# One gather of an 8 KB row a slot in place of two of 4 KB, in the expert lookup of an inference step

## The edit

The host joins the two tables into one of 16,384 rows of 8 KB, u in the first half of a row and v in the second. One indirect DMA a slot brings both into a ring of 7 buffers of 8 KB a partition (56 KB a partition, before 5 x 4 + 8 x 4 = 52 KB). A buffer is free when its v half has been used; before, the u buffers were free after the dot. The residual row x1 is loaded straight into the output buffer `ye`, after the output of the tile before has been stored, and the sum of a tile is built in `yacc`; the buffer `x1e` (4 KB) is gone. On ACT the diagonals of the pair of slots before are written ahead of the GELU of the next pair, and no longer behind it.

```diff
@@ -1072,7 +1072,7 @@
 
 
 SLOTS = [NSLOT] * NT + [NSLOT // 4]
-RU, RV_ = 5, 8
+RING = 7
 DIAGS = 4
 GRP = 2
 HELD = FRONT
@@ -1988,8 +1988,7 @@
         self.f = {n: m.sem("e_" + n) for n in names.split()}
         self.h2_in = [m.sem("e_h2_in0"), m.sem("e_h2_in1")]
         self.y_out = m.sem("e_y_out")
-        self.u_in = [m.sem(f"e_u_in{j}") for j in range(RU)]
-        self.v_in = [m.sem(f"e_v_in{j}") for j in range(RV_)]
+        self.uv_in = [m.sem(f"e_uv_in{j}") for j in range(RING)]
 
     def on_pe(self, c):
 
@@ -2047,12 +2046,9 @@
             elif n == 0:
                 pool.wait_ge(r["idx_ready"], t + 1)
             at = g["idx_s"][:, n:n + 1] if group(t) else idx[:, t % HELD, n:n + 1]
-            some(pool, f["dotted"], c - RU + 1)
-            pool.indirect_dma_start(out=g["ubuf"][:, c % RU, :], out_offset=None, in_=d["peer_u"][0],
-                                    in_offset=bass.IndirectOffsetOnAxis(ap=at, axis=0)).then_inc(self.u_in[c % RU], 16)
-            self.v_free(pool, c - RV_)
-            pool.indirect_dma_start(out=g["vbuf"][:, c % RV_, :], out_offset=None, in_=d["peer_v"][0],
-                                    in_offset=bass.IndirectOffsetOnAxis(ap=at, axis=0)).then_inc(self.v_in[c % RV_], 16)
+            self.v_free(pool, c - RING)
+            pool.indirect_dma_start(out=g["uvbuf"][:, c % RING, :], out_offset=None, in_=d["peer_uv"],
+                                    in_offset=bass.IndirectOffsetOnAxis(ap=at, axis=0)).then_inc(self.uv_in[c % RING], 16)
 
         def tiles():
             yield -1
@@ -2066,9 +2062,8 @@
             for t in range(NTILES):
                 end = number(t, SLOTS[t])
                 yield end + 4
-                some(pool, f["yw"], t)
-                some(pool, f["square"], t)
-                pool.dma_start(g["x1e"][:, :], g["x1_scratch"][t]).then_inc(f["x1e_in"], 16)
+                some(pool, self.y_out, 16 * t)
+                pool.dma_start(g["ye"][:, :], g["x1_scratch"][t]).then_inc(f["x1e_in"], 16)
                 if t == 0:
                     yield end + 15
                     pool.dma_start(g["fnorm"][:, :], d["final_norm"].partition_broadcast(P)).then_inc(f["fin_in"], 16)
@@ -2136,11 +2131,11 @@
                     rows = g["h2e"][:, t % 2, :]
                 act.activation(g["PS"][:, self.HBANK:self.HBANK + 2, :].rearrange("p b c -> p (b c)"), rows, ACT.Copy).then_inc(f["h2_psum"], 1)
             if n % GRP == GRP - 1:
+                if n >= GRP:
+                    diagonals(n // GRP - 1)
                 act.wait_ge(f["dotted"], number(t, lo + n) + 1)
                 of = slice(lo + n + 1 - GRP, lo + n + 1)
                 act.activation(g["acts"][:, of], g["dots"][:, of], ACT.Gelu).then_inc(f["gelu"], 1)
-                if n >= GRP:
-                    diagonals(n // GRP - 1)
 
         def flush():
             diagonals((hi - lo) // GRP - 1)
@@ -2148,7 +2143,7 @@
         def finish():
             yield 8
             act.wait_ge(f["x2"], fi + 1)
-            act.activation(g["x1e"][:, :], g["ye"][:, :], ACT.Square, accum_out=g["sse"][:, :]).then_inc(f["square"], 1)
+            act.activation(g["yacc"][:, :], g["ye"][:, :], ACT.Square, accum_out=g["sse"][:, :]).then_inc(f["square"], 1)
             yield 12
             act.wait_ge(f["mean"], fi + 1)
             act.activation(g["sse"][:, :], g["sse"][:, :], ACT.Sqrt).then_inc(f["root"], 1)
@@ -2169,11 +2164,11 @@
                 return
             at = self.on_pe(c)
             pe.wait_ge(f["diag"], at)
-            pe.wait_ge(self.v_in[c % RV_], 16 * (c // RV_ + 1))
+            pe.wait_ge(self.uv_in[c % RING], 16 * (c // RING + 1))
             if n == 0:
                 some(pe, f["taken"], t)
             for h in range(2):
-                last = pe.matmul(PS[:, h, :], g["diag"][:, (at - 1) % DIAGS, :], g["vbuf"][:, c % RV_, h * 512:(h + 1) * 512],
+                last = pe.matmul(PS[:, h, :], g["diag"][:, (at - 1) % DIAGS, :], g["uvbuf"][:, c % RING, D + h * 512:D + (h + 1) * 512],
                                  start=(n == 0), stop=(n == SLOTS[t] - 1))
             last.then_inc(f["v_used"], 1)
 
@@ -2198,13 +2193,13 @@
         def weighted(n, pair):
             c = number(t, n)
             dve.wait_ge(f["coef"], pair)
-            dve.wait_ge(self.v_in[c % RV_], 16 * (c // RV_ + 1))
+            dve.wait_ge(self.uv_in[c % RING], 16 * (c // RING + 1))
             some(dve, f["summed"], self.on_dve(c) - 1)
-            rows, by = g["vbuf"][:, c % RV_, :], g["coef"][:, n:n + 1]
+            rows, by = g["uvbuf"][:, c % RING, D:2 * D], g["coef"][:, n:n + 1]
             if any(on_dve(number(t, x)) for x in range(n)):
                 dve.scalar_tensor_tensor(g["yacc"][:, :], rows, by, g["yacc"][:, :], ALU.mult, ALU.add).then_inc(f["summed"], 1)
             else:
-                some(dve, f["taken"], t)
+                some(dve, f["square"], t)
                 dve.tensor_scalar(g["yacc"][:, :], rows, by, None, ALU.mult).then_inc(f["summed"], 1)
 
         def slot(n):
@@ -2219,8 +2214,8 @@
                     dve.wait_ge(f["h2_psum"], self.in_psum_to(t))
             c = number(t, lo + n)
             h2 = SK[:, self.HBANK * 512:self.HBANK * 512 + D] if in_psum(t) else g["h2e"][:, t % 2, :]
-            dve.wait_ge(self.u_in[c % RU], 16 * (c // RU + 1))
-            dve.scalar_tensor_tensor(g["ubuf"][:, c % RU, :], g["ubuf"][:, c % RU, :], 1.0, h2, ALU.mult, ALU.mult,
+            dve.wait_ge(self.uv_in[c % RING], 16 * (c // RING + 1))
+            dve.scalar_tensor_tensor(g["uvbuf"][:, c % RING, 0:D], g["uvbuf"][:, c % RING, 0:D], 1.0, h2, ALU.mult, ALU.mult,
                                      accum_out=g["dots"][:, lo + n:lo + n + 1]).then_inc(f["dotted"], 1)
             if n % GRP == 0 and n >= GRP:
                 coefficients(n // GRP - 1)
@@ -2229,28 +2224,28 @@
             coefficients((hi - lo) // GRP - 1)
 
         def finish():
-            y, end = g["ye"][:, :], number(fi, SLOTS[fi] - 1)
+            y, acc, end = g["ye"][:, :], g["yacc"][:, :], number(fi, SLOTS[fi] - 1)
             yield LAG + 0.5
-            some(dve, self.y_out, 16 * fi)
+            some(dve, f["square"], fi)
             dve.wait_ge(f["g2_in"], 16 * (1 + group(fi)))
             dve.wait_ge(f["v_used"], self.on_pe(end))
             if group(fi):
                 dve.tensor_copy(g["h2e"][:, fi % 2, :], SK[:, 0:D]).then_inc(f["fold1"], 1)
                 dve.wait_ge(f["folded"], 1)
-                dve.tensor_tensor(y, SK[:, 2 * 512:4 * 512], g["g2"][:, :], ALU.mult).then_inc(f["taken"], 1)
+                dve.tensor_tensor(acc, SK[:, 2 * 512:4 * 512], g["g2"][:, :], ALU.mult).then_inc(f["taken"], 1)
             elif any(on_dve(number(fi, n)) for n in range(SLOTS[fi])):
                 some(dve, f["summed"], self.on_dve(end))
-                dve.tensor_tensor(y, SK[:, 0:D], g["yacc"][:, :], ALU.add).then_inc(f["taken"], 1)
+                dve.tensor_tensor(acc, SK[:, 0:D], acc, ALU.add).then_inc(f["taken"], 1)
                 yield LAG + 1.5
                 dve.wait_ge(f["taken"], fi + 1)
-                dve.tensor_tensor(y, y, g["g2"][:, :], ALU.mult).then_inc(f["scaled"], 1)
+                dve.tensor_tensor(acc, acc, g["g2"][:, :], ALU.mult).then_inc(f["scaled"], 1)
                 dve.wait_ge(f["scaled"], sum(any(on_dve(number(u, n)) for n in range(SLOTS[u])) for u in range(fi + 1)))
             else:
-                dve.tensor_tensor(y, SK[:, 0:D], g["g2"][:, :], ALU.mult).then_inc(f["taken"], 1)
+                dve.tensor_tensor(acc, SK[:, 0:D], g["g2"][:, :], ALU.mult).then_inc(f["taken"], 1)
             yield LAG + 2.5
             dve.wait_ge(f["taken"], fi + 1)
             dve.wait_ge(f["x1e_in"], 16 * (fi + 1))
-            dve.tensor_tensor(y, y, g["x1e"][:, :], ALU.add).then_inc(f["x2"], 1)
+            dve.tensor_tensor(y, y, acc, ALU.add).then_inc(f["x2"], 1)
             yield 12
             dve.wait_ge(f["square"], fi + 1)
             dve.tensor_scalar(g["sse"][:, :], g["sse"][:, :], 1.0 / D, EPS, ALU.mult, ALU.add).then_inc(f["mean"], 1)
@@ -3294,7 +3289,7 @@
             g["wout_loaded"], g["v_loaded"] = mm.sem("wout_loaded"), mm.sem("v_loaded")
             deltanet(nc, g, d)
             attend_first(nc, g, d, FRONT)
-        for name, shape in (("ubuf", [P, RU, D]), ("vbuf", [P, RV_, D]), ("h2e", [P, 2, D]), ("x1e", [P, D]), ("fnorm", [P, D]), ("ye", [P, D]), ("yacc", [P, D]),
+        for name, shape in (("uvbuf", [P, RING, 2 * D]), ("h2e", [P, 2, D]), ("fnorm", [P, D]), ("ye", [P, D]), ("yacc", [P, D]),
                             ("g2", [P, D]), ("sse", [P, 1]), ("dots", [P, NSLOT]),
                             ("diag", [P, DIAGS, P]), ("gate_s", [P, NSLOT // 4]), ("fold", [P, P])):
             g[name] = m.sb(name, shape)
@@ -3318,6 +3313,7 @@
     nc = bacc.Bacc("TRN2", target_bir_lowering=False, num_devices=1)
     arrays = {name: np.ascontiguousarray(a) for name, a in inputs.items()}
```

(1 more changed line is left out.)

## The computation

```python
def peer_of_one_row(x):                     # x: (1024,)
    eidx, gate = route(x)                   # 128 indices, 128 weights (softmax of the top 16 scores of each head)
    u = peer_u[eidx]                        # (128, 1024)
    act = gelu(u @ x)                       # 128 numbers
    return (gate * act) @ peer_v[eidx]      # (1024,)

h2 = rmsnorm(x1) * (1 + scale2) + shift2
y = rmsnorm(x1 + gate2 * peer(h2)) * final_norm
```

## The kernel as it stood

| what | before |
|---|---|
| time, median of 3 runs | 4079.91 us (4076.91 to 4088.14) |
| span of the profiled execution | 4081.3 us |
| PE busy | 3216.4 us (79%) |
| DVE busy | 2579.3 us (63%) |
| POOL busy | 2302.6 us (56%) |
| ACT busy | 1050.3 us (26%) |
| DMA traffic | 1303.42 MB, mean 319 GB/s |
| gathers of u and v (with tables, first 8 tiles) | 1,024 of each, 1,059 and 1,057 ns of POOL each, 7.8 and 7.7 us from issue to landing |
| chain that ended last, by engine | PE 25%, DMA 19%, DVE 14%, POOL 14%, issue 8%, ACT 3% |

### One profiled run, no edit

The page is one execution under the profiler, slowest core; times in us unless marked ns, Lnnn a source line. Parts: engine busy times, 40 slices in busy tenths (PEclk is TensorE's granted clock), DMA queues, the critical chain, the costliest instruction groups (busy, mean ns, idle before and its releaser), DMA issues.

```text
span 4081.3 us, 37024 instructions
## 1 busy us (share of the span) xinstructions
PE 3216.4 (79%) x11151; PEld 1731.8 (42%) x11151; DVE 2579.3 (63%) x5819; ACT 1050.3 (26%) x2832; POOL 2302.6 (56%) x2217
## 2 busy tenths in 40 slices
PE   7988686689769887985678877597788779769766
PEld 2437453355346434662344435253244235225322
DVE  1327346388869557885677676757656756855754
ACT  2222231122125312332354321211121121121111
POOL 0013000578767567566654575577777777767774
PEclk9989788799979899997899998799999999989998
DMA  9232331999999899889987899899999999999997
GB/s 342 103 138 102 134 139 60 386 326 321 336 347 372 309 344 384 281 310 353 351 285 268 304 346 359 295 409 409 391 403 409 395 403 409 401 396 409 409 355 281
DMA packets 387133, 1303.42 MB, mean 319 GB/s; under 512 B 42757, under 2 KB 47133, under 8 KB 385914
## 3 DMA queue, kind: packets, MB, share of 16 engines
q0 software_dynamic: 308080, 1120.70, 72.2%
q1 hardware_dynamic: 75146, 170.27, 11.3%
q10 hardware_dynamic: 3712, 10.09, 0.7%
HBM read 1270.18 MB, written 35.05 MB: 320 GB/s over the span
## 4 chain that ended last, share of the span: by engine, by line
PE 25%; DMA 19%; DVE 14%; POOL 14%; issue 8%; ACT 3%; SPq 1%; DVEq 0%; ACTq 0%; POOLq 0%
DMA ubuf<-in_peer_u,idx 15%; PE PS L2176 11%; POOL vbuf L2054 7%; POOL ubuf L2051 6%; DVE ubuf L2223 6%; PE PS L2544 3%; PE PS L1820 2%; PE PS L1495 2%; DMA wq<-in_peer_wq 1%; PE PS L2541 1%; PE PS L1431 1%; DMA ubuf<-in_peer_u,idx_s 1%; DVE yacc L2205 1%; PE PS L1467 1%; DMA ckeys<-rest_scratch 1%
## 5 line engine op out<-in xcount | busy, mean ns | idle before, releaser
L2176 PE MATMUL PS<-vbuf,diag 128*128 128x512 f32 x3612 | 1789.5, 636 | 459.1 <-ACT diag L2126 398.1
L2054 POOL DMA_INDIRECT vbuf<-in_peer_v,idx x1024 | 1082.4, 1057 | 678.9 <-PE PS L2176 433.2
L2051 POOL DMA_INDIRECT ubuf<-in_peer_u,idx x1024 | 1084.0, 1059 | 372.9 <-issue 278.7
L2176 PEld LDWEIGHTS PS<-vbuf,diag 128*128 128x128 f32 x3612 | 686.9, 202 | 1309.9 <-issue 722.2
L2223 DVE SCALAR_TENSOR_TENSOR ubuf<-ubuf,PS 128x1024 f32<-128x1024 f32 x544 | 663.5, 1220 | 535.4 <-DMA ubuf<-in_peer_u,idx 474.1
L2223 DVE SCALAR_TENSOR_TENSOR ubuf<-ubuf,h2e 128x1024 f32<-128x1024 f32 x512 | 621.5, 1219 | 268.1 <-DMA ubuf<-in_peer_u,idx 267.5
L2141 ACT ACTIVATE dots<-dots 128x2 f32<-128x2 f32 x528 | 107.1, 203 | 1976.7 <-DVE ubuf L2223 1976.3
L1820 PEld LDWEIGHTS PS<-h2T,wq 128*128 128x128 f32 x2304 | 293.6, 194 | 107.2 <-issue 103.1
L2126 ACT ACTIVATE diag<-ident,dots 128x128 f32<-128x128 f32 x903 | 311.5, 386 | 5.2 <-PE PS L2176 3.9
L1820 PE MATMUL PS<-h2T,wq 128*128 128x128 f32 x2304 | 296.5, 277 | 11.3 <-ACT qhT L1765 7.4
L482 PE MATMUL PS<-w_in_sb,hT 128*128 128x512 f32 (+1 forms) x512 | 202.8, 555 | 3.7 <-DVE hT L507 2.7
(11 more groups left out here) (446 smaller groups left out, 3433.7 us busy)
## 6 DMA issues: line engine op xcount, KB each, us to landing
wq<-in_peer_wq SPq DMA_DIRECT2D x12, 2048.0 KB, 34.2
ubuf<-in_peer_u,idx POOLq DMA_INDIRECT x1024, 7.8
vbuf<-in_peer_v,idx POOLq DMA_INDIRECT x1024, 7.7
w_in_sb<-in_w_in SPq DMA_DIRECT2D x7, 2048.0 KB, 19.9
wst<-in_w_in SPq DMA_DIRECT2D x7, 2048.0 KB, 16.8
wada<-in_w_ada SPq DMA_DIRECT2D x5, 2048.0 KB, 14.9
wq<-in_w_ada SPq DMA_DIRECT2D x5, 2048.0 KB, 9.2
sh<-pre_scratch SPq DMA_DIRECT2D x12, 768.0 KB, 5.6
```

Of the source, the lines that this page charges most:

```text
L2051: pool.indirect_dma_start(out=g["ubuf"][:, c % RU, :], out_offset=None, in_=d["peer_u"][0], in_offset=bass.IndirectOffsetOnAxis(ap=at, axi ...
L2054: pool.indirect_dma_start(out=g["vbuf"][:, c % RV_, :], out_offset=None, in_=d["peer_v"][0], in_offset=bass.IndirectOffsetOnAxis(ap=at, ax ...
L2176: last = pe.matmul(PS[:, h, :], g["diag"][:, (at - 1) % DIAGS, :], g["vbuf"][:, c % RV_, h * 512:(h + 1) * 512], start=(n == 0), stop=(n = ...
```

## Timing with the edit

Change in run time: +1.5%.

The changed kernel took 4,141.62 us (median of 4 runs, 4,136.61 to 4,147.41), against 4,083.1 us for the kernel before in the same session: a ratio of 1.0147, with a 95% interval from 1.0131 to 1.0163. It is 1.5% slower. (The ratios in this document are estimated from all runs of a session and can differ in the fourth digit from the quotient of the two medians, here 1.0143.) The profiled execution has a span of 4,141.6 us.

What follows compares the result with a forecast made beforehand. Transfers were taken to bind from about 2,600 us on, with a changing limit before. From 4,080 us it took 35 (late packets), 15 (earlier packets) and 5 (10 for gathers and diagonals, less 5 at tile ends): 4,025 us, range 3,955 to 4,095.

Steps and rivals of the forecast that it cites:

- about pay: Ring and diagonals: earlier diagonals bring PE's use forward by up to a slot, about paying for one buffer fewer.
- the earlier gathers: Middle stage: the new gather starts sooner after a buffer comes free; 10 us together with the earlier diagonals.
- the holding of the u half: Middle stage: u buffers held until PE has used v; named only in the slower case, about 0.6 us a wait.
- the way to a slower kernel: Middle stage: 106 PE waits each starve dots about 0.6 us longer, packets no cheaper; about 4,140 us; slower 0.18.
- the saving of the late stage: Transfer-bound late slots: 8 packets an engine instead of 16 save about 0.06 us a slot, 35 us over some 575.
- The packets: DMA queues: same bytes in half as many packets, saving 35 us in late slots and 15 us in earlier ones.
- its line: DMA queues: line through 153 ns for 3,638 bytes and 98 ns for 2,266, about 8 ns a packet beside bytes.
- The halved GpSimd time: POOL: one of two gather issues removed, 0.96 us a slot, worth nothing in the late stretch.
- The order of ACT: ACT: earlier diagonals bring PE's use forward by up to a slot; 10 us together with sooner gathers.

## Review

### Why the prediction was wrong

The prediction said 4,025 us, with a range from 3,955 to 4,095 and a chance of 0.68 for faster. The kernel took 4,141.6 us, 1.5% more than before.

**Main cause: the ring holds too few slots for the time that a buffer is held.** In the change one buffer serves u and v together, so every gather waits until PE has used the v rows seven slots back. Before, v had eight buffers, and u's five were free as soon as the dot was done. With one buffer more, a ring of 8, the changed kernel takes 4,035.4 us, against 4,146.3 with 7 buffers and the same parts left out (the rows of two scalings, replaced with ones). With 6 it takes 4,543.5 us. The whole step from 4,080.7 to 4,141.6 us divides like this (the times are of up to three sessions, whose times for the kernel before lie within 3 us):

| step | time, us | difference |
|---|---|---|
| kernel before | 4,080.7 | |
| residual row in the output buffer, diagonals ahead of the GELU, rings of 5 and 8 | 4,070.7 | -10 |
| 7 v buffers in place of 8 | 4,139.9 | +69 |
| u in the same ring of 7, freed by PE's use of v, still two gathers | 4,189.8 | +50 |
| one gather of 8 KB rows: the change | 4,141.6 | -48 |

Point by point:

- **The step that failed** was that the earlier diagonals "about pay" for a ring one buffer shorter than the v ring, with 10 us to the good for them and the earlier gathers together. With the old rings the diagonals and the moved residual row gained 10 us, while one v buffer less cost 69: the kernel with both, and all else as before, was 59 us slower than the kernel before. The two act for the most part in different stages. In the common ring of 7, with the diagonals behind the GELU again, the first 512 slots took 19 us more and the last 544 took 197 more. An eighth buffer was worth 65 us in the first 512 slots and 45 in the last. So in the early stage, where PE also does projection, attention and routing in a fixed order, there was little that could pay for the missing buffer. That PE comes to a slot there by its own program order, and not by the diagonal, is the likely reason; it is not shown by a run of its own.
- **The second error** was to leave the holding of the u half without a price in the sum and to name it only in the way to a slower kernel. It measured 50 us. That way, u starved in 106 waits of the middle stage, named a right mechanism, and its 4,140 us are almost the time measured, but this was luck. It left out the missing v buffer (69 us) and took the packets as no cheaper (they gained 48), and the late stage lost as well, 19 us.
- **That the saving of the late stage is "all of it on the path"** held for most slots. The median distance of two dots fell by 0.07 us, from 2.56 to 2.49, where the prediction had 0.06; over 543 distances that is 38 us, and the prediction had 35 (for 575 late slots, where the trace has 544). What it missed are the other slots: the stage takes 119 us beyond 543 times its median distance, where it took 62. That is 57 us lost and 38 won, the 19 us that the late stage is longer.
- **The packets** were sized nearly rightly. The prediction had about 8 ns of fixed cost a packet, and 35 + 15 = 50 us for the kernel. By its line a packet of 7,183 bytes takes about 295 ns; the queue shows 291. Joining the two gathers inside the same ring gained 48 us, from 4,189.8 to 4,141.6. That this is so near to 50 is partly luck, since it was some 40 us in the late stage and 7 in the early one, and was measured where the ring was short. With enough buffers the late stage was 25 us shorter than before (1,427.2 against 1,452.2 us with a ring of 8).
- **The halved GpSimd time** (2,302.6 to 1,189.1 us busy) was rightly given little by itself. The runs do not separate it from the packets: both are in the 48 us.
- **The order of ACT** mattered far more than forecast, but only once the ring was tight. With the diagonals behind the GELU again the changed kernel took 4,375.1 us, 233 us more.

For the late stage the runs give a rule of thumb for the mean pace of a slot: the turn of a buffer divided by the number of buffers, as long as this is more than the transfers need. The turn is 18.7 us from the ring of 6 and 19.0 from the ring of 7; with the diagonals one slot later it is 21.5. The rule is for the mean alone: with 7 buffers 413 of the 543 distances were at most 2.6 us, and the rest made up the mean of 2.71. Of the turn 8.5 us are the gather, from issue to landing (median of the whole kernel). The Trainium skill, "DMA: Bandwidth & Descriptors", section "Anatomy of one DMA — SWDGE (gpsimd) path", fits a DMA on this path with 2.0 us plus bytes / 436e3; for a slot of 1,048,576 bytes that is an estimate of 4.4 us. The traces have about twice that, 8.5 us with 7 buffers, and it grows with the gathers that can be under way: 7.9 us with 6 buffers, 10.6 with 8. The Trainium skill, "Trainium Kernel Development and Optimization", section "Best Practices", says that consistent bubbles can mean that SBUF or PSUM ran out. The traces agree in part. An eighth buffer, which fitted only when 8 KB of other rows were left out, gained 111 us, and the rate from 2,200 to 2,500 us rose from 303 to 329 GB/s with it; but the lost time lies in some slots and is not one gap that repeats.

### What to carry to other kernels

When two streams are joined into one buffer, price the longest hold: take the time from the issue of a load to the release of its buffer, divide it by the number of buffers, and compare it with the pace of the stage. If they are close, as 19.0 / 7 = 2.71 us against 2.67 here, the ring has no slack left for the slots in which the last reader comes late, and it costs time although the transfers still bind most slots. Compare means with means: the median slot showed only the gain here, 2.49 us against 2.56. The waits of the engine that issues the loads don't show it either, for from 1,100 to 2,500 us they were as long with a ring of 8 (855.4 us), which was 111 us faster, as with 7 (848.3). A change that earns on transfers (48 us here) is worth having only if the ring stays deep enough to keep them fed. Count buffers by their last reader, not by bytes: with the same two gathers a slot, 56 KB in the joined ring took 4,189.8 us and 52 KB in two rings 4,070.7.

### What the runs showed of the hardware

A PE that idled more also worked slower. Its busy time for the same 11,151 matmuls was 3,187.5 us with a ring of 8 and 3,338.7 us with a ring of 6, at mean granted clocks of 0.912 and 0.884, and the mean of an expert matmul rose from 627 to 660 ns. Where PE's use is what frees the buffers, a stall may so cost more than its own length; no run isolates this. The time of a packet grew nearly in line with its bytes up to 8 KB rows (98, 153 and 291 ns for 2,266, 3,638 and 7,183 bytes), with about 8 ns fixed by the first two. In the eight stretches of 80 us between 3,040 and 3,680 us all DMA traffic of the core ran at up to 422 GB/s with 8 KB rows and 8 buffers, where the kernel before, with 4 KB rows, had at most 410.
